# Attention in a layer kernel: scores with keys on partitions, and values times probabilities with ones beside the values

**Trace summary.** The page is one execution under the profiler, slowest core; times in us unless marked ns, Lnnn a source line. Parts: engine busy times, 40 slices in busy tenths (PEclk is TensorE's granted clock), DMA queues, the critical chain, the costliest instruction groups (busy, mean ns, idle before and its releaser), DMA issues.

```text
span 1550.8 us, 24970 instructions
## 1 busy us (share of the span) xinstructions
PE 1423.3 (92%) x8773; PEld 1121.5 (72%) x8774; DVE 892.1 (58%) x1783; ACT 420.8 (27%) x844; POOL 364.3 (23%) x515
## 2 busy tenths in 40 slices
PE   4999998999999989999999899999999999999950
PEld 1654457878988878744434588899988989999950
DVE  5238648888788776344518655545454545454446
ACT  0221033334333335211210133313232232232212
POOL 1001036010000100034320033333332333333337
PEclk9999998999999999999999999999999999999985
DMA  9715410000000001340151799959699798885453
GB/s 320 285 55 169 157 45 1 1 1 1 1 1 1 1 1 48 118 181 28 41 203 55 258 295 337 339 112 303 168 345 287 221 291 241 259 251 108 95 138 160
DMA packets 132191, 229.64 MB, mean 148 GB/s; under 512 B 6269, under 2 KB 99830, under 8 KB 132086
## 3 DMA queue, kind: packets, MB, share of 16 engines
q1 hardware_dynamic: 116262, 170.67, 31.7%
q0 software_dynamic: 15872, 58.20, 15.9%
HBM read 187.96 MB, written 42.47 MB: 149 GB/s over the span
## 4 chain that ended last, share of the span: by engine, by line
PE 59%; DMA 21%; DVE 10%; issue 3%; POOL 2%; DVEq 1%; ACT 1%; SPq 1%; POOLq 0%; ACTq 0%
DMA acc_rows<-arena,id_out 19%; PE psum L633 9%; PE psum L1285 6%; PE psum L524 6%; PE psum L1134 5%; PE psum L644 4%; PE psum L548 4%; PE psum L1177 3%; PE psum L1122 3%; PE psum L1265 2%; PE psum L1267 2%; PE psum L1266 2%; DVE nmax L1642 2%; DVE arena L1523 2%; DVE arena L905 2%
## 5 line engine op out<-in xcount | busy, mean ns | idle before, releaser
L633 PEld LDWEIGHTS psum<-arena 128*128 128x128 f32 x2432 | 277.6, 193 | 13.5 <-issue 9.8
L633 PE MATMUL psum<-arena 128*128 128x128 f32 x2432 | 280.6, 276 | 5.7 <-issue 4.0
L905 DVE SCALAR_TENSOR_TENSOR arena<-psum,w_now,gates 128x512 f32<-128x512 f32 x108 | 76.1, 746 | 187.9 <-DMA acc_rows<-arena,id_out 168.3
L644 PE MATMUL psum<-parts 128*128 128x512 f32 x648 | 163.2, 401 | 15.0 <-DVE parts L898 14.9
L1285 PE MATMUL psum<-arena 128*128 128x64 f32 x1280 | 158.7, 272 | 0.0
L1285 PEld LDWEIGHTS psum<-arena 128*128 128x128 f32 x1280 | 154.9, 194 | 0.5 <-issue 0.5
L644 PEld LDWEIGHTS psum<-parts 128*128 128x128 f32 x648 | 118.3, 189 | 41.2 <-DVE parts L898 18.5
L1642 DVE TENSOR_REDUCE nmax<-psum 128x1 f32<-128x1280 f32 x64 | 95.3, 1488 | 52.6 <-PE psum L1267 52.4
L696 ACT ACTIVATE arena<-psum 128x128 f32<-128x128 f32 x108 | 29.9, 277 | 350.7 <-PE psum L633 350.7
L633 PEld LDWEIGHTS psum<-arena,arena_b 128*128 128x128 f32 x1024 | 116.2, 192 | 3.5 <-issue 2.9
L633 PE MATMUL psum<-arena,arena_b 128*128 128x128 f32 x1024 | 117.2, 275 | 1.0 <-issue 1.0
(11 more groups left out here) (255 smaller groups left out, 2126.0 us busy)
## 6 DMA issues: line engine op xcount, KB each, us to landing
arena<-in_exp_wg SPq DMA_DIRECT2D x24, 1024.0 KB, 8.1
arena<-in_exp_wu SPq DMA_DIRECT2D x24, 1024.0 KB, 12.0
arena<-in_exp_wd SPq DMA_DIRECT2D x24, 1024.0 KB, 15.4
arena<-in_ada_w SPq DMA_DIRECT2D x19, 1024.0 KB, 5.2
arena_b<-in_exp_wg SPq DMA_DIRECT2D x8, 1024.0 KB, 8.9
arena_b<-in_exp_wu SPq DMA_DIRECT2D x8, 1024.0 KB, 11.9
arena_b<-in_exp_wd SPq DMA_DIRECT2D x8, 1024.0 KB, 15.4
arena_b<-in_ada_w SPq DMA_DIRECT2D x5, 1024.0 KB, 12.3
```

What stands on the lines that cost most here:

```text
L633: mm = nc.tensor.matmul(bank(f, P, m * P), w[:, k, f * P:(f + 1) * P], xeT[:, k, :], start=k == 0, stop=k == KD - 1)
L644: mm = nc.tensor.matmul(bank(4 + h), a[:, k, :], w[:, k, HALVES[h]], start=k == 0 and term == 0, stop=k == 1 and term == 2)
L905: ins = stt(ye[:, HALVES[h]], bank(4 + h), w_now[:, 0:1], gates[:, 1, HALVES[h]], ALU.mult, ALU.mult)
```

**Old kernel.**

| what | value |
|---|---|
| time, median of 3 runs (lowest to highest) | 1550.19 us (1547.45 to 1551.8) |
| span of the profiled execution | 1550.8 us |
| attention units, first score product to last value product | 229.7 to about 649 us of the span |
| busy from 230 to 650 us: TensorE / VectorE / ScalarE / GpSimd | 399.02 / 320.00 / 160.28 / 47.00 us |
| transposes of the probabilities (line 1177) from 243 to 655 us | 630 instructions, 93.0 us, mean 276 ns |
| subtraction that makes a low part (line 1484), 96x512 out of PSUM | 0.687 us each |
| ScalarE: exponential of 128x1280 / copy of 128x512 out of PSUM | 1.328 / 0.585 us each |
| one q slot, 8 products of 128x192 (line 1183) | 1.27 us of weight loads, 1.57 us of products |
| output projection (line 524) | starts at 651.44 us |

**Task.**

```python
def one_block(args):
    qn_b, qrr_b, qr0_b = args
    s_nope = jnp.einsum('bqhd,bkhd->bhqk', qn_b, kn_all)
    s_rope = jnp.concatenate([
        jnp.einsum('bqhr,bkr->bhqk', qr0_b, kr_ctx),
        jnp.einsum('bqhr,bkr->bhqk', qrr_b, kr_lat)],
        axis=-1)
    p = jax.nn.softmax((s_nope + s_rope).astype(jnp.float32) * ATTN_SCALE, axis=-1)
    return jnp.einsum('bhqk,bkhd->bqhd', p.astype(v_all.dtype), v_all)
```

**Change tried.** Attention becomes 16 passes, one for each head and half of the queries (512), of ten steps, one for each tile of 128 keys. A step forms the 128x512 scores with keys on partitions, in three float32r products with 97 contraction rows: the 97th row is 1 on the key side and minus the row's maximum on the query side. ScalarE takes the exponential and copies it to a float32r high part; VectorE (6 of ten steps) or GpSimd (4 of ten) subtracts to get the low part. Three float32r products add V times the probabilities into one bank over the ten steps; V's weights hold 64 columns of ones, so that 64 of the 128 output rows are the sum. At the end of a pass VectorE takes the reciprocal of 64x512 sums and multiplies. The maximum comes from a separate product of the high parts alone, with queries on partitions (two or four products for each of five groups in a pass), one pass ahead; it is transposed into the query side's 97th row. The transposes of the probabilities and of the outputs, and their copies, are gone. ScalarE now makes the high parts of a new head's operands, and VectorE the low ones. The taps are spread over the first 126 of 160 steps. GpSimd does the pooling before the first rotation of queries, and fills the rows of ones and zeros. Buffers, and the places of the output weights and of two expert slots, move.

```diff
-UNITS = HEADS * LT
+PASSES = 2 * HEADS
+STEPS = PASSES * NT
+LAG = 2
+RING = 3
 TAP_FIRST = 2
-TAP_STEP = 45
+TAP_END = 126
+POOL_LO = (1, 3, 6, 8)
+MAX_AT = {0: -1, 1: 0, 3: 1, 5: 2, 7: 3}
...
-        KT_lo = [part(OC + 3328 * n + 2 * SEQ, KEYS) for n in range(2)]
-        probs = cut(OB + 6656, 2 * KEYS, 2)
-        Opair = [cut(OC + 8192, SEQ, LT), cut(OB + 9216, SEQ, LT)]
-        wout = cut(OC, KD * D, KD)
-        probsT = cut(OD, 2 * KEYS, 2, NT)
+        O_LO = OB + 6656
+        O_QK = O_LO + 4 * NT * P
+        QT_lo = [part(O_QK + 3328 * n, 2 * SEQ, 2) for n in range(2)]
+        KT_lo = [part(O_QK + 3328 * n + 2 * SEQ, KEYS) for n in range(2)]
+        V = cut(OE, NT * HEADS * VD, NT)
+        V_hi, V_lo = ([part(O_LO + NT * P * (2 * n + m), NT * P, NT) for n in range(2)] for m in range(2))
+        O_FREE = O_QK + 6656
+        prob = [cut(OD + 512 * n, 512) for n in range(RING)]
+        prob_lo = [rounded["prob_parts"][:, 512 * n:512 * (n + 1)] for n in range(RING)]
+        prob_hi = [rounded["prob_parts"][:, 512 * n:512 * (n + 1)] for n in (3, 4)] + [part(O_FREE, 512)]
+        inv_sum = cut(O_FREE + 512, 512)
...
-                if kind == "P":
-                    _, i, part = name
-                    if part == 0:
-                        pe.wait_ge(probs_ready, i + 1)
-                    for t in range(4 * part, min(4 * part + 4, NT)):
-                        mm = nc.tensor.transpose(o[:, (t - 4 * part) * P:(t - 4 * part + 1) * P],
-                                                 probs[:, i % 2, t * P:(t + 1) * P], ident)
+                if kind == "shift":
+                    g = name[1]
+                    pe.wait_ge(max_ready, g + 1)
+                    for u in range(4):
+                        mm = nc.tensor.transpose(o[:, u * P:(u + 1) * P], top[:, g % 2, u:u + 1].to_broadcast([P, P]), ident)
...
+            def row_pass(g, u):
+                h, half = g // 2, g % 2
+                p, n = h % 2, (NT // 2) * g + u + 1
+                if h == 1:
...
+                for named, _ in prep_slots(h):
+                    if named[0] == "kn" or (named[0] != "q" and named[-1] == half):
+                        kept_high(pe, named)
+                if n >= 1:
+                    pe.wait_ge(row_max, n)
+                at = 4 * half * P
+                if u < 0:
+                    for t in range(4):
+                        mm = nc.tensor.matmul(bank(t // 2, CTX, CTX * (t % 2)), QT_hi[p][0:HD, 1, at + t * P:at + (t + 1) * P],
+                                              KT_hi[p][0:HD, 0:CTX], start=True, stop=True)
+                else:
+                    for n in range(2):
+                        mm = nc.tensor.matmul(bank(n), QT_hi[p][0:HD, 0, at + u * P:at + (u + 1) * P],
+                                              KT_hi[p][0:HD, CTX + 512 * n:CTX + 512 * (n + 1)], start=True, stop=True)
+                mm.then_inc(row_scores, 1)
...
+            def scores(s):
...
+                if t == 0:
+                    slot_cleared(pe, ("shift", g))
+                    for named, _ in prep_slots(h):
+                        if named[0] == "kn" or (named[0] != "q" and named[-1] == half):
+                            slot_cleared(pe, named)
+                    if g == 0:
+                        pe.wait_ge(presets, 1)
+                if s >= 2:
+                    pe.wait_ge(probs_ready, s - 1)
+                o = bank(BANK_S[s % 2])
+                keys, cols = slice(t * P, (t + 1) * P), slice(512 * half, 512 * (half + 1))
+                raw = int(t < CT)
+                q_hi, q_lo = QT_hi[p][0:HD + 1, raw, cols], QT_lo[p][0:HD + 1, raw, cols]
+                k_hi, k_lo = KT_hi[p][0:HD + 1, keys], KT_lo[p][0:HD + 1, keys]
+                nc.tensor.matmul(o, k_hi, q_hi, start=True, stop=False)
+                nc.tensor.matmul(o, k_lo, q_hi, start=False, stop=False)
+                nc.tensor.matmul(o, k_hi, q_lo, start=False, stop=True).then_inc(scores_ready, 1)
+            def values(s):
+                g, t = s // NT, s % NT
+                h = g // 2
+                o = bank(BANK_O[g % 2])
+                if t == 0 and g >= 2:
+                    pe.wait_ge(O_kept, g - 1)
+                pe.wait_ge(high_ready, s + 1)
+                if t == 0 and g % 2 == 0:
+                    pe.wait_ge(value_low, h + 1)
+                v_hi, v_lo = V_hi[h % 2][:, t, :], V_lo[h % 2][:, t, :]
+                nc.tensor.matmul(o, v_hi, prob_hi[s % RING], start=t == 0, stop=False)
+                nc.tensor.matmul(o, v_lo, prob_hi[s % RING], start=False, stop=False)
+                low_made(pe, s)
+                nc.tensor.matmul(o, v_hi, prob_lo[s % RING], start=False, stop=t == NT - 1).then_inc(values_done, 1)
+            for u in range(-1, 4):
+                row_pass(0, u)
+            slot(("shift", 0), "a")
+            for s, named in enumerate(slots_at):
+                g, t = s // NT, s % NT
+                for name, b in named:
+                    if name[0] == "shift":
+                        slot(name, b)
+                if s < STEPS:
+                    scores(s)
+                if t in MAX_AT and g + 1 < PASSES:
+                    row_pass(g + 1, MAX_AT[t])
+                for name, b in named:
+                    if name[0] != "shift":
+                        slot(name, b)
+                if LAG <= s < STEPS + LAG:
+                    values(s - LAG)
             stage3_tensor(pe)
@@ -1314,28 +1376,30 @@
...
+            def exp(s):
+                act.wait_ge(scores_ready, s + 1)
+                if s >= RING:
+                    act.wait_ge(values_done, s - RING + 1)
+                nc.scalar.activation(prob[s % RING], bank(BANK_S[s % 2]), ACT.Exp, scale=SCALE).then_inc(probs_ready, 1)
+                act.wait_ge(probs_ready, s + 1)
+                nc.scalar.copy(prob_hi[s % RING], prob[s % RING]).then_inc(high_ready, 1)
+            def value_half(h):
+                if h >= 2:
+                    act.wait_ge(values_done, 2 * NT * (h - 1))
+                nc.scalar.copy(V_hi[h % 2][:, :, 0:VD], V[:, :, VD * h:VD * (h + 1)]).then_inc(value_high, 1)
...
+            def value_rest(h):
+                dve.wait_ge(value_high, h + 1)
+                nc.vector.tensor_tensor(V_lo[h % 2][:, :, 0:VD], V[:, :, VD * h:VD * (h + 1)],
+                                        V_hi[h % 2][:, :, 0:VD].bitcast(F32), ALU.subtract).then_inc(value_low, 1)
+            def keep_max(g, u):
+                n = (NT // 2) * g + u + 2
+                dve.wait_ge(row_scores, n)
+                if u < 0:
+                    nc.vector.tensor_reduce(top[:, g % 2, 4:8], psum[:, 0:4 * CTX].rearrange("p (t k) -> p t k", t=4),
+                                            AX.X, ALU.max).then_inc(row_max, 1)
+                else:
+                    nc.vector.tensor_reduce(top[:, g % 2, u:u + 1], psum[:, 0:SEQ], AX.X, ALU.max).then_inc(row_max, 1)
+                if u == 3:
+                    dve.wait_ge(row_max, n)
+                    nc.vector.tensor_tensor(top[:, g % 2, 0:4], top[:, g % 2, 0:4], top[:, g % 2, 4:8], ALU.max)\
+                        .then_inc(max_ready, 1)
+            def low_half(s):
+                if s % NT not in POOL_LO:
+                    dve.wait_ge(high_ready, s + 1)
+                    nc.vector.tensor_tensor(prob_lo[s % RING], prob[s % RING], prob_hi[s % RING].bitcast(F32), ALU.subtract)\
+                        .then_inc(low_dve, 1)
+            def keep_output(g):
+                h, half = g // 2, g % 2
+                o = bank(BANK_O[g % 2])
+                dve.wait_ge(values_done, NT * (g + 1))
+                if g >= 1:
+                    dve.wait_ge(O_kept, g)
+                nc.vector.reciprocal(inv_sum[0:VD, :], o[VD:P, :]).then_inc(inverse, 1)
+                dve.wait_ge(inverse, g + 1)
+                nc.vector.tensor_tensor(mixT[VD * (h % 2):VD * (h % 2 + 1), h // 2, 512 * half:512 * (half + 1)],
+                                        o[0:VD, :], inv_sum[0:VD, :], ALU.mult).then_inc(O_kept, 1)
+            for u in range(-1, 4):
...
+            pool.wait_ge(pdif_ready, 2)
+            pool.wait_ge(job_done, ring.of[("ca", 1, 1)][0] + 1)
+            then(nc.gpsimd.memset(KT_hi[0][HD:HD + 1, :].bitcast(F32), 1.0))
+            then(nc.gpsimd.memset(KT_hi[1][HD:HD + 1, :].bitcast(F32), 1.0))
+            then(nc.gpsimd.memset(part(O_QK, 6656)[HD:HD + 1, :].bitcast(F32), 0.0))
+            for n in range(2):
+                nc.gpsimd.memset(V_lo[n][:, :, VD:P].bitcast(F32), 0.0)
+                ins = nc.gpsimd.memset(V_hi[n][:, :, VD:P].bitcast(F32), 1.0)
+            ins.then_inc(presets, 1)
+            rope_q(0)
+            def low_half(s):
+                pool.wait_ge(high_ready, s + 1)
+                nc.gpsimd.tensor_tensor(prob_lo[s % RING], prob[s % RING], prob_hi[s % RING].bitcast(F32), ALU.subtract)\
+                    .then_inc(low_pool, 1)
+            for s in range(STEPS):
```

(156 more changed lines are left out.)

182 lines of the change are left out of this document (47 added, 135 removed).

**After the run.** Run time stayed within half a per cent, up by 0.48%.

| | before | changed |
|---|---|---|
| median time, us (lowest to highest) | 1550.99 (1547.45 to 1551.83) | 1558.12 (1556.99 to 1559.73) |
| span of the profiled execution, us | 1550.8 | 1557.7 |
| TensorE / VectorE / ScalarE / GpSimd busy, us | 1423.3 / 892.1 / 420.8 / 364.3 | 1393.7 / 943.0 / 516.4 / 471.5 |
| mean granted clock of TensorE | 0.974 | 0.959 |

The ratio is 1.0048, with a 95% interval of 1.0033 to 1.0062: the changed kernel is half a per cent slower, where 12 us less were forecast.

What follows compares the result with a forecast made beforehand. In attention the pace was to pass from TensorE to VectorE: 317 us for the first part, 78 for the last 34 steps, about 16 for maxima and last reciprocal, together 411 against 421, so 1538 us, range 1505 to 1563.

Steps and rivals of the forecast that it cites:

- TensorE needs 340 us where it needed 415.: Attention: without transposes and 64-column value products, with 160 steps of six float32r products, TensorE needs about 340 us, before about 415.
- VectorE takes over, with about 360 us.: Attention: VectorE becomes the pace-setter, its reductions, taps, low halves, reciprocals and multiplications summing to about 360 us.
- The first part of the steps: Attention's steps before step 126, where most of VectorE's work falls: put at 317 us instead of 292, for reciprocal stalls.
- A reciprocal of 3.7 us stalls TensorE each time.: Attention passes: with buffers two or three steps deep, each 512-wide reciprocal stalls TensorE; first part 317 us instead of 292.
- The last 34 steps take 78 us, the first maxima and the last reciprocal 16.: End and edges of attention: last 34 steps follow TensorE, 78 us; first five maxima and last reciprocal add about 16 us.
- The way to the other side: Attention: VectorE's in-order queue and GpSimd's subtractions stretch each pass by 1.5 us more, kernel 1562 us; chance of slower 0.20.

**Why the prediction was wrong.**

**The main cause.** The change takes 9% of TensorE's busy time out of the attention (399.9 us before, 364.5 after), and none of it reaches the end, since VectorE takes over: its work there rose from 321.0 to 359.4 us, of which 16 reciprocals 512 columns wide are 53.7 us. Ten of these are followed by a wait of TensorE for something later in VectorE's in-order queue, 24.7 us in all. Attention lasts 420.2 us where it lasted 421.7. With a copy in place of the reciprocal alone (the division by the sum is then left out), VectorE has 41.8 us less to do, attention takes 385.7 us, and the kernel 1521.69 us, faster than before by 1.8%. The other part is ahead of attention: GpSimd's pooling now runs beside VectorE's modulation sums, and attention starts 9.7 us later. With the pooling held back until 171 us, at which place TensorE waits less for what stands behind those sums, the new layout took 1552.79 us, no longer distinguishable from before (ratio 1.0009, 0.9997 to 1.0021).

**"TensorE needs 340 us where it needed 415."** Somewhat low: with copies in place of the reciprocals TensorE was busy for 350.9 us of an attention of 385.7, with the reciprocals for 364.5 of 420.2. The 364.5 us hold more stretches at the lower clock, for which the forecast had no term and in which a product of 512 columns follows the one before by 0.43 us instead of 0.23.

**"VectorE takes over, with about 360 us."** Right: 359.4 us. Single terms were off by a little: the reciprocal took 3.36 us, not 3.7; a low half of the probabilities 0.78 us instead of 0.69, and a tap 1.36 instead of 1.32, both beside GpSimd's subtractions. The first part of the steps was put at 317 us and took 318 us (from 253.8 to the scores of step 126 at 572.2 us).

**"A reciprocal of 3.7 us stalls TensorE each time."** Right in kind and near in size, though not each time. The forecast added 25 us for it to 292 us of VectorE's work in the first part; the trace has 24.7 us of waits behind ten of the 15 reciprocals ahead of the last, 21.3 us of them in the first part, and with copies in their place 3.9 us were left. That 317 us came out within 2 us is in part luck: VectorE was busy for 285.5 us of this part, not 292, and idle for 32.9, not 25. With the reciprocal in two halves, two steps apart, the waits behind it were 25.2 us and the time rose to 1574.06 us: shorter pieces alone did not help, since what TensorE waits for still stands behind all of it in the queue. The coupling isn't one to one: 41.8 us less of VectorE's work gave 34.5 us back, and 24.4 us more cost 14.0 us of attention, with all low halves on VectorE (1574.95 us).

**"The last 34 steps take 78 us, the first maxima and the last reciprocal 16."** They took 83 us (to the last product at 655.3 us) and 18.7 us: 14.4 us up to the first scores and 4.3 us of wait before the projection. In the last steps TensorE doesn't set the pace alone: its waits for VectorE there add up to 7.6 us. With two pairs of banks for the first maxima, the 14.4 became 9.5 us. Together, attention was put at 411 us and took 420.2; 7.7 of these 9 us are in these two terms.

**The step that failed.** The forecast summed the attention alone, and took what lies ahead of it as unchanged. That is 9.7 of the 20 us between the 1538 us forecast and the 1558 measured; the 9 us in the terms above are nearly all of the rest. The diff moves GpSimd's pooling ahead of the first rotation of queries. In that stretch VectorE's sums of 128x256 took 0.652 us each instead of 0.489, TensorE waited 6.6 us for a result that stood behind them in VectorE's queue, ran its next 16 products in 10.06 us instead of 7.03, and reached head 0 at 217.2 instead of 206.6 us. The Trainium skill, "SBUF — State Buffer", section "SBUF: two separate sides", calls the port pair that VectorE and GpSimd share "an exclusive lock, not a bandwidth split". The trace agrees: an instruction of VectorE that takes 0.34 us took 2.51 us, until just behind the end of GpSimd's addition of 2.35 us.

It isn't the slower sums as such: with the pooling held back they still took 0.628 us each, but TensorE waited 1.8 us behind them instead of 6.6, and head 0 started at 207.5 us.

**The way to the other side.** The forecast named one: passes stretched by 1.5 us each through VectorE's queue and GpSimd's subtractions, and 1562 us. The number is near the measured one by luck. It asks for 24 us more in attention, which came out 9 us over the forecast; taps and low halves grew by 11 us of VectorE's work (39 ns for each of 60 taps, 90 ns for each of 96 low halves), and the shorter reciprocals took 5 us of it back.

**Why moving the pooling wasn't free, and wasn't the whole.** In the kernel before it had been slowing the first attention units: moved ahead there, with nothing else changed, it delayed attention by 9.5 us and shortened it from 421.7 to 413.3 us. Like for like, by one trace of each, the new attention (420.2 us) is 6.9 us longer than the old one without the pooling beside it. That is the fairer measure of what the new layout did, and the forecast had read the 421.7 us as the price of TensorE's work alone.

**What stays open.** How much the lower clock itself costs is known only roughly: with copies in place of the reciprocals TensorE's same products were busy for 13.6 us less, and its idle time fell by 20.9 us. Why some kernels also lose time behind the attention is not known: 5.1 us with halved reciprocals, 4.0 us with all low halves on VectorE. Nor is it known whether halved reciprocals at other steps would shorten the waits.

**What to carry to other kernels.**

When a change takes work off the engine that sets the pace, sum the new work of the engine next to it, with every wide form of an operation priced by its columns: a reciprocal that took 0.155 us at one column took 3.36 us at 512 and was the third largest item. Give the stretches ahead of and behind the change a line each in the sum, above all where work of GpSimd is moved: it costs VectorE time wherever it lands, so ask what VectorE does there, and whether someone waits for it: here the same slowed sums cost 10 us ahead of attention at one place and 1 us when they came 30 us later. With queries on partitions, the sums of 128 queries are one column; with queries in columns, every query is a column of the reciprocal.

**What the runs showed of the hardware.**

- A reciprocal takes 6.25 ns a column: 3.359 us at 512 columns, 1.759 us at 256. A copy of the same 64x512 out of PSUM takes 0.693 us, and a reduction 1.215 us for 1024 columns. The Trainium skill, "VectorE: DVE Perf Modes", section "First, the fixed hardware budget", names an iterative divide "with a repeat count of 8". Read as eight cycles a column at the 0.96 GHz of the page's specifications, that is an estimate of 4.27 us for 512; the measured 3.36 us is about six such cycles, and decides.
- GpSimd's subtraction of 128x512 took a mean of 1.47 us in the changed kernel, VectorE's 0.67 to 1.79 us, with a median of 0.68: most run undisturbed, and a few get longer, as one of 1.78 us beside a subtraction of GpSimd. With no subtractions on GpSimd the longest of VectorE's took 1.10 us.
- In the changed kernel TensorE's granted clock fell to the lower level in seven places between 265 and 655 us, each time at the end of a wait for VectorE of 2.16 to 3.82 us or within 2 us behind it; behind one wait of 2.53 us it stayed full. These are two windows at and behind the end of a wait of 3.08 us, at 493.27 us:

```profile
493.00:495.00 2.00, 1.71 (x6) 1.10 (x7) 2.00 (x3) 0.49 (x1) 0.00 (x0) 0.99 0.03 8
495.00:497.00 2.00, 2.00 (x8) 1.68 (x7) 2.00 (x3) 1.31 (x3) 0.00 (x0) 0.50 0.00 0
```

- In and behind the 14.4 us in which TensorE waited for each maximum, its granted clock was 0.50 from 245 to 260 us and full again only from 265 us on, as these windows of the changed kernel show:

```profile
240.00:245.00 5.00, 2.03 (x6) 0.80 (x4) 2.57 (x3) 2.52 (x3) 0.00 (x0) 0.74 0.01 3
245.00:250.00 5.00, 2.34 (x4) 1.00 (x4) 2.33 (x2) 0.00 (x0) 0.00 (x0) 0.50 0.00 0
...
255.00:260.00 5.00, 4.80 (x13) 2.50 (x11) 2.77 (x3) 2.52 (x5) 0.95 (x1) 0.50 0.00 0
260.00:265.00 5.00, 5.00 (x15) 2.89 (x13) 3.25 (x5) 2.64 (x5) 0.32 (x1) 0.72 0.01 2
265.00:270.00 5.00, 5.00 (x20) 3.21 (x19) 4.24 (x5) 3.59 (x7) 4.55 (x5) 1.00 0.00 0
```
